# Squares, gate groups, deviations, setup steps and state rotations placed anew in a two-layer trunk on eight cores

**Profile.** The page is one execution under the profiler, slowest core; times in us unless marked ns, Lnnn a source line. Parts: engine busy times, 40 slices in busy tenths (PEclk is TensorE's granted clock), DMA queues, the critical chain, the costliest instruction groups (busy, mean ns, idle before and its releaser), DMA issues.

```text
span 1554.0 us, 24200 instructions; the slowest of 8 cores (1536.2 to 1554.0 us)
## 1 busy us (share of the span) xinstructions
PE 1390.0 (89%) x7568; PEld 642.4 (41%) x7568; DVE 852.5 (55%) x1163; ACT 749.0 (48%) x1303; POOL 705.4 (45%) x575
## 2 busy tenths in 40 slices
PE   4799898999999998889998989999787899998697
PEld 2344343333444443334343445554233445553243
DVE  2566484332324647677856937651478827542643
ACT  3534646776443364577665631234555521244433
POOL 0164033644554602349955435451734525543636
PEclk9999998999999999999989999999989999999899
DMA  8723105332882230311137597883159596963147
GB/s 211 135 40 70 28 1 91 113 96 92 275 226 37 30 49 5 62 21 62 62 103 236 192 183 194 188 187 101 20 115 318 215 226 176 206 136 72 27 143 264
DMA packets 141611, 194.39 MB, mean 125 GB/s; under 512 B 29120, under 2 KB 104656, under 8 KB 141392
## 3 DMA queue, kind: packets, MB, share of 16 engines
q1 hardware_dynamic: 94272, 157.29, 33.8%
q0 software_dynamic: 47216, 35.56, 15.9%
HBM read 163.35 MB, written 48.23 MB: 136 GB/s over the span
## 4 chain that ended last, share of the span: by engine, by line
PE 67%; DVE 9%; ACT 8%; issue 7%; DMA 5%; POOL 2%; SPq 1%; DVEq 0%; ACTq 0%; POOLq 0%
PE psd L1050 9%; PE psd L1704 6%; PE psf L1704 6%; PE psf L1050 5%; PE psd L1813 5%; PE psd L1260 4%; PE psd L1195 4%; PE psd L1224 3%; DVE Y L600 3%; PE psf L1217 3%; PE psd L1203 2%; PE psd L1749 2%; PE psd L1048 2%; PE psd L326 2%; PE psd L1799 2%
## 5 line engine op out<-in xcount | busy, mean ns | idle before, releaser
L1050 PE MATMUL psd<-hT,wr 128*128 128x512 bf16 x848 | 198.3, 379 | 2.2 <-ACT Y L1348 2.2
L1427 ACT ACTIVATE R<-psd 128x1024 bf16<-128x1024 f32 (+3 forms) x160 | 142.8, 897 | 83.9 <-PE psd L1203 83.0
L1704 PE MATMUL psd<-hT,wr 128*128 128x512 bf16 x512 | 123.0, 384 | 3.8 <-ACT Vt L336 1.9
L1050 PEld LDWEIGHTS psd<-hT,wr 128*128 128x128 bf16 x848 | 82.6, 98 | 100.8 <-issue 3.3
L1704 PE MATMUL psf<-hT,wr 128*128 128x512 bf16 x512 | 120.9, 379 | 1.8 <-DVE gbT L1931 1.7
L408 POOL TENSOR_TENSOR Y<-Y 128x1024 f32<-128x1024 f32 x32 | 76.8, 2401 | 92.6 <-DVE Y L402 83.3
L928 POOL TENSOR_TENSOR qkT<-Y 32x512 bf16<-32x512 f32 x64 | 80.5, 1258 | 77.8 <-DVE Y L516 77.7
L388 ACT ACTIVATE qkT<-psd 128x1024 bf16<-128x1024 f32 x64 | 65.5, 1024 | 96.0 <-PE psd L1813 52.3
L1050 PE MATMUL psf<-hT,wr 128*128 128x512 bf16 x432 | 103.4, 383 | 0.0
L408 POOL TENSOR_TENSOR qkT<-qkT 128x1024 f32<-128x1024 f32 x32 | 75.1, 2347 | 60.0 <-DVE qkT L402 59.9
L1224 PE MATMUL psd<-R,Vt 128*64 128x512 bf16 (+3 forms) x640 | 93.9, 367 | 1.5 <-DVE Y L774 0.4
(11 more groups left out here) (232 smaller groups left out, 2867.5 us busy)
## 6 DMA issues: line engine op xcount, KB each, us to landing
out<-Y SPq DMA_DIRECT2D x32, 512.0 KB, 3.4
out<-qkT SPq DMA_DIRECT2D x32, 512.0 KB, 3.3
Y<-x SPq DMA_DIRECT2D x26, 512.0 KB, 4.8
wr<-e_w_in POOLq DMA_DIRECT2D x12, 1024.0 KB, 10.4
xb<-x SPq DMA_DIRECT2D x22, 512.0 KB, 4.1
Y<-blob_scratch SPq DMA_DIRECT2D x32, 320.0 KB, 5.2
qkT<-x SPq DMA_DIRECT2D x16, 512.0 KB, 4.6
R<-tab_scratch SPq DMA_DIRECT2D x32, 256.0 KB, 6.4
```

Of the source, the lines that this page charges most:

```text
L1050: ins = e.matmul(psf[4 + n % 3][:], lhsT=w[:, k, m * 128:(m + 1) * 128], rhs=hT[:, k, c * 512:(c + 1) * 512], start=(k == 0), stop=(k == 7))
L1427: e.activation(out=PT[n % 3][:, :, off:512], in_=psd[n % 2][:, :].rearrange("p (a q) -> p a q", a=2)[:, :, off:512], func=AF.Exp, scale=sc ...
L1704: ins = e.matmul(bank[:], lhsT=w[:, k, m * 128:(m + 1) * 128], rhs=hT[:, k, c * 512:(c + 1) * 512], start=(k == 0), stop=(k == 7))
```

**Old kernel.**

| | before |
|---|---|
| median of three runs | 1560.96 us (1554.96 to 1564.63) |
| profiled execution, its time | 1555.57 us |
| span of the slowest core in it | 1554.0 us |
| spans of the eight cores | 1536.2 to 1554.0 us |
| TensorE matmul busy | 1390.0 us (89%) |
| VectorE busy | 852.5 us (55%) |
| ScalarE busy | 749.0 us (48%) |
| GpSimd busy | 705.4 us (45%) |

**Computes.**

```python
def even_mixer(h, w_in, pool_w, pool_scale, w_out):          # layer 0
    q, k, v, ga, pu, gb = split(h @ w_in)                    # 512 columns each
    att = moba_attention(rope(q), rope(k), v) * silu(ga)     # 4 heads, own block + top 3 past blocks of 256
    pool = multiscale_pool(pu, pool_w, pool_scale) * silu(gb)
    return concatenate([att, pool]) @ w_out

def odd_mixer(h, w_in, lam, dt, b, c, d, glu_w, glu_b, dw, ln_g, ln_b, pw, w_out):   # layer 1
    su, gc, ca, cb, gd = split(h @ w_in)                     # 512 columns each
    y = s5_ssm(su, lam, dt, b, c, d)                         # complex diagonal states: 32 groups of 64
    ya, yb = split(y @ glu_w + glu_b)
    ssm_out = ya * sigmoid(yb) * silu(gc)
    g = causal_depthwise_conv(ca * sigmoid(cb), dw)          # 31 taps
    n = (g - mean(g)) * rsqrt(var(g) + EPS) * ln_g + ln_b    # over the 512 channels
    conv_out = (silu(n) @ pw) * silu(gd)
    return concatenate([ssm_out, conv_out]) @ w_out
```

**Modification.** Nine edits. (1) The squares of the first normalisation write a scratch buffer (`junk`) rather than the buffer of the scaled rows, and VectorE's scaling waits for the transposes in their place. (2) The gate's norms of layer 0 use four products of 32 output columns each, at four column positions, rather than four accumulated products of 128 columns with a mask, and the mask's load is gone. (3) The rotations of layer 1's states are made by VectorE within its setup, and their store is issued ahead of the quarter's other two. (4) Setup steps in the attention move: starts 17, 36, 52, 67 for 20, 36, 50, 65, and three ScalarE steps to places 0, 1, 6 for 3, 4, 8. (5) The gate groups of slots 30 and 31 run behind the gated product; their evictions sit between the first SiLUs. (6) The reciprocal roots of the deviations are made in two halves, ahead of pieces 3 and 9. (7) Ten rather than eight buffers for centred tiles (the scan's R is added). (8) Half of the output weight (wo0) is loaded during the late centring. (9) VectorE's late gates follow the new count.

```diff
-            s0 = (20, 36, 50, 65)
+            s0 = (17, 36, 52, 67)
...
                 def scale_rows(call, tt):
                     i, o = norm_slot(call, tt), 16 * call + tt
                     e.wait_ge(n_rt, o + 1)
+                    if call == 0 and tt >= 2:
+                        e.wait_ge(n_tr, tt - 1)
...
+                def double(t, lo, w, np_):
+
+                    k0, t_ = t
+                    A4 = w1[:, 0:np_ * 2 * w].rearrange("p (a r k) -> p a r k", a=np_, r=2)
+                    B4 = w2[:, 0:np_ * 2 * w].rearrange("p (a r k) -> p a r k", a=np_, r=2)
+                    src = t_[:, :, :, 1 - k0:w + 1 - k0]
...
+                    tt_(A4, src, ec, ALU.mult)
+                    tt_(B4, src, es_, ALU.mult)
+                    tt_(t_[:, :, 0, lo + 1 - k0:lo + 1 + w - k0], A4[:, :, 0, :], B4[:, :, 1, :], ALU.subtract)
+                    tt_(t_[:, :, 1, lo + 1 - k0:lo + 1 + w - k0], A4[:, :, 1, :], B4[:, :, 0, :], ALU.add)
...
+                def setup_rotations(q):
+
+                    if q:
+                        e.wait_ge(p_tabst, 16 * q)
+                    else:
+                        e.wait_ge(o_x, 16)
+                    e.wait_ge(p_dve, n[0])
+                    e.memset(tabq[:, :, 0, 0:1], 1.0).then_inc(p_dve, 1)
+                    e.memset(tabq[:, :, 1, 0:1], 0.0).then_inc(p_dve, 1)
+                    n[0] += 2
+                    cp_(tabq[:, :, :, 1:17], base[:, 4 * q:4 * q + 4])
+                    for m in range(4, 8):
+                        double((0, tabq), 1 << m, min(1 << m, 255 - (1 << m)), 4)
+                    at["tab", q] = n[0]
...
                         if q == 0:
                             setup_turns()
+                        setup_rotations(q)
                         setup_toeplitz(q)
...
-                        if b and 3 <= pi <= 6:
-                            rotations(pi - 3)
...
-                        ins = e.matmul(psf[0][:], lhsT=onesm[:, h, :], rhs=sqt[h // 2][:, h % 2, :], start=(h == 0), stop=(h == 3))
+                        ins = e.matmul(psf[0][32 * h:32 * h + 32, :], lhsT=onesb[:, 0:32], rhs=sqt[h // 2][:, h % 2, :], start=True, stop=True, tile_position=(0, 32 * h))
...
-                    if o >= 2:
+                    if call:
                         e.wait_ge(n_tr, o - 1)
                     c0 = 4 * tt
-                    e.activation(out=hb[tt % 2], in_=xs[i], func=AF.Square, accum_out=nst[:, c0:c0 + 1]).then_inc(n_sq, 1)
+
+                    e.activation(out=hb[tt % 2] if call else junk, in_=xs[i], func=AF.Square, accum_out=nst[:, c0:c0 + 1]).then_inc(n_sq, 1)
...
-            NU = 8
-            u1 = [gu[:, i * 1024:(i + 1) * 1024].bitcast(F32) for i in range(4)] + [t.rearrange("p r k -> p (r k)") for t in tab]
+            NU = 10
+            u1 = [gu[:, i * 1024:(i + 1) * 1024].bitcast(F32) for i in range(4)] + [t.rearrange("p r k -> p (r k)") for t in tab + R]
...
-                    e.wait_ge(l_mm, mm + 80)
-                    loadl1(e, "wo0", b)
...
                     for n in range(NU, 16):
                         center(n)
+                        if n == NU + 3:
+                            e.wait_ge(l_mm, mm + 80)
+                            loadl1(e, "wo0", b)
...
                     w1_ready(e, "glu", b)
                     e.wait_ge(u_out, 512 * (b + 1))
                     for n in range(16):
                         glu(b, n)
+
+                    for s in (30, 31):
+                        slot_group(b, s, 0)
+                        slot_group(b, s, 1)
...
-                        if n == 4:
-
+                        if n in (3, 9):
+
+                            hf = n // 9
                             e.wait_ge(c_dv, 8 * (b + 1))
-                            e.activation(out=m2, in_=m2, func=AF.Ln, bias=EPS).then_inc(c_rs, 1)
-                            e.wait_ge(c_rs, 2 * b + 1)
-                            e.activation(out=m2, in_=m2, func=AF.Exp, scale=-0.5).then_inc(c_rs, 1)
+                            v = m2[:, 2 * hf:2 * hf + 2, :]
+                            e.activation(out=v, in_=v, func=AF.Ln, bias=EPS).then_inc(c_rs, 1)
+                            e.wait_ge(c_rs, 4 * b + 2 * hf + 1)
+                            e.activation(out=v, in_=v, func=AF.Exp, scale=-0.5).then_inc(c_rs, 1)
...
                     for n in range(16):
                         c, ct = n // 4, n % 4
+                        if n in (1, 3):
+                            evict(b, 30 + n // 2)
                         e.wait_ge(c_u, 16 * b + n + 1)
```

More of the change, by code:

```diff
@@ L31, in host_consts @@
     esel = np.zeros((128, 8, 128), np.float32)
-    onesm = np.zeros((128, 4, 128), np.float32)
     for h in range(4):
-        onesm[:, h, 32 * h:32 * h + 8] = 1.0
         for n in range(8):
@@ L37, in host_consts @@
     c["esel"] = esel
-    c["onesm"] = onesm
     p32 = np.zeros((128, 128), np.float32)
@@ L421, in layer0 @@
             selall, stab = r8.f("selall", 8, 4, 32), r8.f("stab", 1024)
-            onesm, poolw = r8.bf("onesm", 4, 128), r8.bf("poolw", 4, 128)
+            poolw = r8.bf("poolw", 4, 128)
             gm, top8 = r8.f("gm", 4, 8, 8), r8.f("top8", 4, 8, 8)
@@ L466, in layer0 @@
             psbF = psb[:, :].bitcast(F32)
-            pw1, pw2 = R8[:, 3072:4096], stab
             pool_at = [(3 - q % 4, q // 4) for q in range(16)]
@@ L722, in setup_g @@
                     at["G", q] = n[0]
+                def double(t, lo, w, np_):
[3 more added lines that the diff above has]
+                    src = t_[:, :, :, 1 - k0:w + 1 - k0]
+                    ec = t_[:, :, 0:1, lo - k0:lo + 1 - k0].broadcast_to([128, np_, 2, w])
+                    es_ = t_[:, :, 1:2, lo - k0:lo + 1 - k0].broadcast_to([128, np_, 2, w])
+                    tt_(A4, src, ec, ALU.mult)
+                    tt_(B4, src, es_, ALU.mult)
+                    tt_(t_[:, :, 0, lo + 1 - k0:lo + 1 + w - k0], A4[:, :, 0, :], B4[:, :, 1, :], ALU.subtract)
+                    tt_(t_[:, :, 1, lo + 1 - k0:lo + 1 + w - k0], A4[:, :, 1, :], B4[:, :, 0, :], ALU.add)
                 def setup_turns():
@@ L728, in setup_turns @@
                     for m in range(4):
[L729 to L737, removed]
+                        double((1, base), 1 << m, 1 << m, 16)
+                def setup_rotations(q):
[11 more added lines that the diff above has]
+                    at["tab", q] = n[0]
                 def setup_toeplitz(q):
@@ L881, in _ @@
                 for q in range(4):
+                    e.wait_ge(p_dve, at["tab", q])
+                    e.dma_start(out=tab_d[4 * q:4 * q + 4].rearrange("a p r k -> p a r k"), in_=tabq).then_inc(p_tabst, 16)
                     e.wait_ge(p_dve, at["T", q])
@@ L887, in _ @@
                     e.dma_start(out=blob_d[4 * q:4 * q + 4, :, 0:1024].rearrange("a p n -> p a n"), in_=blq).then_inc(p_blst, 16)
-                    e.wait_ge(p_pool, 3 + 2 * (4 + q) + 19 * (q + 1))
-                    e.dma_start(out=tab_d[4 * q:4 * q + 4].rearrange("a p r k -> p a r k"), in_=tabq).then_inc(p_tabst, 16)
                 e.wait_ge(i_gb, 32)
@@ L917, in _ @@
                 e.memset(selall, 0.0).then_inc(p_pool, 1)
-                e.dma_start(out=onesm, in_=cd["onesm"][:, :, :]).then_inc(a_cp, 16)
                 e.dma_start(out=poolw, in_=e_pool_w.rearrange("g c d -> c g d")).then_inc(a_cp, 16)
@@ L959, in _ @@
                         e.memset(wc4, 0.0).then_inc(p_pool, 1)
[L961 to L984, removed]
                     cg = 0
@@ L992, in _ @@
                                 e.wait_ge(a_ot, 16 + 2 * pi + u + 1)
-                                own(e.tensor_tensor(out=ot[:, u, :], in0=ot[:, u, :], in1=g[u], op=ALU.mult))
+                                e.tensor_tensor(out=ot[:, u, :], in0=ot[:, u, :], in1=g[u], op=ALU.mult).then_inc(p_pool, 1)
                         e.wait_ge(a_ri, 8 * b + pi + 1)
@@ L997, in _ @@
                             if b:
-                                e.wait_ge(p_pool, made[0] - 1 + u)
+                                e.wait_ge(p_pool, 3 + 2 * pi + u + 1)
                             e.tensor_tensor(out=g[u], in0=ot[:, u, :], in1=rinv, op=ALU.mult).then_inc(a_ga, 1)
-                        if b and 3 <= pi <= 6:
-                            rotations(pi - 3)
                         if b == 0:
@@ L1131, in project @@
                             if b == 0:
-                                e.wait_ge(a_cp, 80)
+                                e.wait_ge(a_cp, 64)
                         elif q % 2 == 0:
@@ L1356, in setup_act @@
                 def setup_act(n):
-                    if n == 3:
+                    if n == 0:
                         e.activation(out=ones512[:], in_=onesb[:], func=AF.Copy, scale=1.0 / 512).then_inc(p_sc, 1)
@@ L1361, in setup_act @@
                         e.activation(out=dtv, in_=dtB, func=AF.Exp).then_inc(p_sc, 1)
-                    elif n == 4:
+                    elif n == 1:
```

(24 more changed lines are left out.)

**Outcome.** Change in run time: -0.97%.

The changed kernel took 1543.31 us (median; 1542.24 to 1550.6), the kernel before 1560.96: a ratio of 0.9903, 95% interval 0.9877 to 0.9928. Executions in which the cores of one die ran at a lower clock are left out of every ratio, and a ratio is of the executions that remain, not the quotient of two medians. The profiled execution of the changed kernel has a span of 1540.6 us on its slowest core (the eight: 1525.1 to 1540.6), with TensorE's matmuls 1363.4 us busy, VectorE 866.6, ScalarE 753.9 and GpSimd 637.1.

What follows compares the result with a forecast made beforehand. Three stretches were taken to lose TensorE time: the start, layer 1's gaps and the second attention. Gains of 9 + 14 + 2 (clock) + 1 = 26 us gave 1535 us, 8 times in 10 between 1519 and 1553.

Steps and rivals of the forecast that it cites:

- Norms: Gate norms, forecast to keep their number of matmuls: no change in time.
- Start: Chain of waits at the start: with its own buffer the square runs ahead, 9 us less over some 12 tiles.
- Layer 1: Between convolution and pointwise product: gate groups fill the last gap, ten tiles centred early; 7 us net per sequence, 14 in all.
- the halves of the roots: Layer 1: the split roots load ScalarE's tables twice, named among what is given back, without its own price.
- The 2 us from the clock: Layer 1, where the granted clock fell to 0.70 in the last gap: 2 us gained from the clock.
- The late output weight may land just at its use: Layer 1, listed as given back; in the slow case the weight lands late by 4 us twice.
- Second attention: GpSimd gives its rotations to VectorE, whose own instructions should shorten without GpSimd's contention: 1 us gained.
- The feared stall of 8 us a quarter: Second attention, slow case: VectorE's setup comes too late for ScalarE and TensorE; with the late weight, 1575 us.

**Why the prediction was right in the time and wrong in its reasons.**

The time forecast was 1535 us (1519 to 1553), and 1543.31 was measured: inside the range, but for another reason. The main cause of the gain is an edit that was counted as nothing. With the column-tiled norms alone, put into the kernel before, the time fell to 0.992 of it; with all edits it fell to 0.9903, and with all but the norms to 0.995. The stretches with the norms became 5.1 and 4.0 us shorter, of 14.5 us that the median core gained.

- *Norms: "keep their number of matmuls: no change".* This step failed. The number stays, but four products in four column groups of 32 run at the same time, where four that fill 128 columns follow one another: from the first of the four to the next group it was 0.86 us and is 0.33. With 16 norms that makes 8.5 us; the stretches showed 9.1. The Trainium skill, page "TensorE: Matmul & The Clock Gate", section "Why this matters for your kernels", says that products of few output columns run concurrently when each lands in its own column group, and gives 2.38 times for three such; this trace agrees that they run together, with 0.40 us for four where one takes 0.389, and 0.86 / 0.33 = 2.6 times against four of 128 columns.

- *Start: 9 us less, because the square waits for the buffer that the transposes read.* This step failed: the stretch is 56.2 us before and 56.4 after. The wait for the buffer never was the one that ended last. The square of a tile also stands in ScalarE's list behind the eviction of the value group of three tiles earlier, and TensorE runs that group right after the transposes that release the buffer, so the buffer is free before the list comes to the square. The trace of the kernel before showed it: in its first 80 us the squares waited 7.7 us, all of it for their input, and the evictions 20.6 us for TensorE. With the wait for the buffer gone, the list held the pace at 3.43 us a tile, 3.39 before. Moving the squares two tiles further ahead in that list brought the stretch to 40.6 us and the kernel from 0.9903 to 0.9797. The room was there, and was larger than the 9 us forecast, since TensorE's own work, 2.17 us a tile, then sets the pace, and not the 2.6 that ScalarE was reckoned at or the 2.4 of TensorE.

- *Layer 1: 7 us a sequence, and 2 from the clock.* The moves were right, their price was not. The gate groups filled the late gap (the pointwise product fell from 23.6 to 17.2 us, the statistics from 18.9 to 13.4), but the gated product rose from 37.2 to 44.9, so that a sequence gained 0.7 and 2.1 us. The term that was too small is the halves of the roots (the reciprocal roots of the layer norm's deviations), which the forecast named without a price of its own. Before, one pass of the roots lay under GpSimd's eight centrings, which hold up the gating that TensorE waits for, so both cost one hole of 3.42 us. In halves, the first still lies under the centrings, and the second, with two table loads of 1.28 us around 2.2 us of work, makes a hole of its own: 3.63 us, with four matmuls behind it at 1.86 us for 1.03 and twelve at 4.64 for 2.89. By these rows the second half costs 3.63 + 0.83 + 1.75 = 6.2 us, an estimate. With the roots in one piece and all else changed, the gated product took 38.8 us, the five stretches of a sequence 79.0 and 78.6 us for 85.8 and 85.9 before, and the kernel 0.9831: the 7 us a sequence are there. Ten centrings rather than eight cost little: the hole behind them is 5.65 us for 3.42. The 2 us from the clock did not come as forecast: the late gap has its clock back (0.70 before, 0.94 and 1.00 after), but the gated product with its two holes lost some (0.91 and 0.94 before, 0.88 and 0.84 after, in stretches of 20 us).

- *The late output weight may land just at its use.* It did not cost: from pointwise product to output it is 0.9 us before and after.

- *Second attention: 1 us gained, since VectorE's instructions shorten when GpSimd is freed.* The direction held: its 128 x 512 products fell from 1301 to 967 ns, and the attention took 164.8 us for 166.8; the stretch after it fell by 1.4. The feared stall of 8 us a quarter did not come: TensorE's longest wait for the setup there was 1.7 us. What the rotations alone bring was not run apart; the three variants of the changed kernel showed 163.2 to 163.9 us in that stretch, the kernel before with the norms alone 167.5. The Trainium skill, page "SBUF — State Buffer", section "Summary: rules for kernel authors", says that when a VectorE instruction with two inputs from that memory and a GpSimd instruction that reads it meet, the second to issue is blocked until the first is done; the shorter products agree, with 967 ns for 1301, though no run freed GpSimd alone.

So one term forecast at 9 was 0, one at 16 was 3, and one at 0 was 9. A gain of 26 us was forecast and 17.7 came; that the sum lay in the range was luck.

**What to carry to other kernels.**

Before a wait is priced, see in the trace that it is the one that ends last: an in-order list can hold an instruction longer than the semaphore that is to be taken away, and then only the place in the list frees it (here 15.8 us of 56.4). Work hidden under another engine's delay is free only as one piece; cut in two, the second piece looks for a cover of its own. And matmuls are counted by what they keep busy, not by number: narrow products in different column groups cost about as much together as one (0.40 us for four, 0.389 for one).

**Not expected of the hardware.**

A hole of TensorE in the gated product costs more than its idle time, as the clock fell with it here. After TensorE had waited 5.65 us, the next eight matmuls took 3.57 us instead of 1.89, and the granted clock between 1078.2 and 1081.5 us was 0.50, the lower of its two levels (1.2 and 2.4 GHz). After the wait of 3.63 us it was 0.54 between 1097 and 1103 us. In the kernel before, the stretch of 20 us in which TensorE was busy for 9.85 us showed 0.70; where the gate groups filled that gap, the clock was 0.94 and 1.00.
